# Two-layer streaming encoder step: the convolution's transposes move to another PSUM bank and to other attention units

## The diff under test

The convolution's transposes no longer use `acc`; they are users of bank T, put in its order ahead of the unit's probabilities. They stand in units 23 (tile 0), 24 (tiles 1 and 2), 27 (tile 3) and 28 (tile 4), where they stood in 24 (0, 1), 25 (2, 3) and 26 (4). In unit 23 the transpose stands between the two filler halves, in 24 the two stand on either side of the sample heads, in 27 and 28 between the two matmuls of the embedding. The variance moves from unit 27 to unit 28, after the last tile's statistics, and the five normalisations from units 28 to 31 and the one before to units 29 (two), 30 (two) and 31 (one).

```diff
-BLOCKS = ["u0", "zA", "u1", "ga", "gc", "cv", "pe0", ...]
+BLOCKS = ["u0", "zA", "u1", "ga", "gc", "pe0", ...]
-CONV_OUT = {UNITS - 8: (0, 1), UNITS - 7: (2, 3), UNITS - 6: (4,)}
+CONV_OUT = {UNITS - 9: (0,), UNITS - 8: (1, 2), UNITS - 5: (3,), UNITS - 4: (4,)}
 # order of the shared banks, per unit
                 order["T"].append((l, ("q", h + 1)))
+            order["T"] += [(l, ("cv", t)) for t in CONV_OUT.get(u, ())]
             order["T"].append((l, ("p", NB + u)))
 # TensorE
             def turn_conv(t):
-                pe.wait_ge(acc_drained[t], BLK[l, "cv"])
+                name = ("cv", t)
+                fill_wait(pe, (l, name))
                 pe.wait_ge(conv_done, CONVS * (l + 1))
                 for c in range(4):
-                    last = flip(acc[t][:, P * c:P * (c + 1)], VTv[:, t, c, :])
-                last.then_inc(acc_filled[t], 1)
+                    last = flip(quad(name)[:, c, :], VTv[:, t, c, :])
+                fill_inc(last, (l, name))
                 filler(NB + u, slice(0, 1))
-                filler(NB + u, slice(1, None))
+                embedding = 0 <= u - EMBED < TILES
+                if embedding:
+                    if u == EMBED:
+                        copied_wait(pe, (l, "p2"))
+                    embed(0, u - EMBED, (0,))
                 for t in CONV_OUT.get(u, ())[:1]:
                     turn_conv(t)
+                filler(NB + u, slice(1, None))
                 if u == SAMPLE_HEADS:
                     sample_heads()
+                if embedding:
+                    embed(0, u - EMBED, (1,))
                 for t in CONV_OUT.get(u, ())[1:]:
                     turn_conv(t)
-                if 0 <= u - EMBED < TILES:
-                    if u == EMBED:
-                        copied_wait(pe, (l, "p2"))
-                    embed(0, u - EMBED)
 # ScalarE
-                for t in CONV_OUT.get(u, ()):
-                    act.wait_ge(acc_filled[t], BLK[l, "cv"] + 1)
-                    copy(VT[:, 512 * t:512 * (t + 1)], acc[t][:, :]).then_inc(acc_drained[t], 1)
-                    if u == SAMPLE_HEADS and t == 0:
+                for n, t in enumerate(CONV_OUT.get(u, ())):
+                    if n:
                         filled_wait(act, (l, "oa"))
                         drain_inc(copy(OTOK[:, TILES - 1, :], bank((l, "oa"))[:, :]), (l, "oa"))
+                    name = ("cv", t)
+                    filled_wait(act, (l, name))
+                    drain_inc(copy(VTv[:, t, :, :], quad(name)), (l, name))
                 filler_out(NB + u)
 # VectorE
-                if u == UNITS - TILES - 1:
+                if u == UNITS - 4:
                     norm_of_conv()
-                elif u >= UNITS - TILES:
-                    normed(u - UNITS + TILES)
+                elif u > UNITS - 4:
+                    for t in range(TILES)[2 * (u - UNITS + 3):2 * (u - UNITS + 4)]:
+                        normed(t)
```

More of the change, by code:

```diff
@@ L34 @@
 MAGIC = float(0x5F3759DF)
-BLOCKS = ["u0", "zA", "u1", "ga", "gc", "cv", "pe0", "pe1", "oa0", "oa1", "oc0", "oc1", "pg0", "pg1"]
+BLOCKS = ["u0", "zA", "u1", "ga", "gc", "pe0", "pe1", "oa0", "oa1", "oc0", "oc1", "pg0", "pg1"]
 BLK = {(l, name): l * len(BLOCKS) + i for l in range(DEPTH) for i, name in enumerate(BLOCKS)}
@@ L49, in parts_of @@
     return 1 if b[:2] == "pe" else 2 if b[0] == "o" else 4
-CHUNKS = [(l, b, c) for l in range(DEPTH) for b in BLOCKS if b != "cv" for c in range(parts_of(b))]
+CHUNKS = [(l, b, c) for l in range(DEPTH) for b in BLOCKS for c in range(parts_of(b))]
 CHUNK = {c: j for j, c in enumerate(CHUNKS)}
@@ L1491, in conv_stats @@
             def conv_stats(t):
-                dve.wait_ge(acc_drained[t], BLK[l, "cv"] + 1)
+                copied_wait(dve, (l, ("cv", t)))
                 nc.vector.bn_stats(BN6[:, t, :], VT[:, 512 * t:512 * (t + 1)]).then_inc(stats_ready, 1)
```

## The program it belongs to

```python
q_lat = jnp.einsum('bthn,rhn->bthr', q_nope, w_uk)
o_lat = prompt_attention(q_lat, q_rope, ckv_new, kr_new)   # 8 heads, 4 query blocks of 128
o_a = jnp.einsum('bthr,rhv->bthv', o_lat, w_uv).reshape(b, t, WIDTH_A)
y_a = rmsnorm(o_a * jax.nn.silu(g_a), ln_out_a)

u = u_val * jax.nn.sigmoid(u_gate)
v = causal_dwconv(jnp.concatenate([past, u], axis=1), conv_w, conv_b)   # 31 taps, 512 channels
v = jax.nn.silu(layernorm(v, ln_conv_g, ln_conv_b))
y_c = rmsnorm(v * jax.nn.silu(g_c), ln_out_c)

h = h + jnp.concatenate([y_a, y_c], axis=-1) @ w_out
gate = jax.nn.sigmoid(rmsnorm(h, ln_pg) @ w_pg)
h = h + gate * (p @ w_pe)
```

## Where the time went without the edit

| | |
|---|---|
| time, median of 3 | 826.05 us (825.76 to 826.73) |
| profiled execution: time, span | 826.73 us, 824.9 us |
| TensorE matmuls, busy | 781.3 us, 95% of the span |
| VectorE busy | 567.6 us, 69% |
| ScalarE busy | 411.3 us, 50% |
| chain that ended last | TensorE 82%, ScalarE 8%, VectorE 6% |
| TensorE clock granted, units of both layers | 1.00 where looked at (204 to 296 us) |

### One profiled run, no edit

The page is one execution under the profiler, slowest core; times in us unless marked ns, Lnnn a source line. Parts: engine busy times, 40 slices in busy tenths (PEclk is TensorE's granted clock), DMA queues, the critical chain, the costliest instruction groups (busy, mean ns, idle before and its releaser), DMA issues.

```text
span 824.9 us, 10487 instructions
## 1 busy us (share of the span) xinstructions
PE 781.3 (95%) x3782; PEld 603.7 (73%) x3782; DVE 567.6 (69%) x1093; ACT 411.3 (50%) x944; POOL 54.4 (7%) x94
## 2 busy tenths in 40 slices
PE   6999999999999999999999999999999999999992
PEld 4788777656766578888888878775667656888881
DVE  3327968898994786546462688689999567655455
ACT  3556635553455562353374474556445547233534
POOL 5000123100000220000000011220000000000000
PEclk9999999999999999999999999999999999999996
DMA  9622222110000163322272223120100004342203
GB/s 299 195 73 77 72 67 81 36 52 25 27 1 1 42 201 116 129 77 77 67 253 68 77 72 88 49 70 27 52 27 0 1 9 150 101 128 74 77 1 127
DMA packets 40569, 65.26 MB, mean 79 GB/s; under 512 B 7774, under 2 KB 19898, under 8 KB 40502
## 3 DMA queue, kind: packets, MB, share of 16 engines
q1 hardware_dynamic: 37354, 58.45, 22.1%
q0 software_dynamic: 3104, 6.12, 2.5%
q10 hardware_dynamic: 60, 0.02, 0.0%
HBM read 57.86 MB, written 7.17 MB: 79 GB/s over the span
## 4 chain that ended last, share of the span: by engine, by line
PE 82%; ACT 8%; DVE 6%; issue 1%; DMA 1%; SPq 0%; DVEq 0%; ACTq 0%
PE acc L600 18%; PE acc L602 18%; PE acc L601 18%; PE sharedT L534 4%; PE acc L714 4%; PE sharedO L800 4%; PE sharedT L775 4%; PE sharedS L786 3%; DVE VT L1379 2%; ACT JUNK L949 2%; PE sharedO L534 1%; PE sharedT L769 1%; PE sharedS L534 1%; ACT WHI L953 1%; DVE WLO L1314 1%
## 5 line engine op out<-in xcount | busy, mean ns | idle before, releaser
L600 PE MATMUL acc<-WHI,XHI 128*128 128x512 f32 (+1 forms) x720 | 302.9, 421 | 3.1 <-DVE WLO L1314 2.3
L602 PE MATMUL acc<-WHI,XLO 128*128 128x512 f32 (+1 forms) x720 | 279.1, 388 | 0.0
L601 PE MATMUL acc<-WLO,XHI 128*128 128x512 f32 (+1 forms) x720 | 278.6, 387 | 0.0
L1379 DVE SCALAR_TENSOR_TENSOR VT<-UX,CWT,VT 128x640 f32<-128x640 f32 x240 | 211.8, 883 | 5.2
L1314 DVE SCALAR_TENSOR_TENSOR WLO<-WR,GT,WHI 128x512 fp32r<-128x512 f32 (+1 forms) x144 | 100.1, 737 | 103.0 <-ACT WHI L953 102.9
L600 PEld LDWEIGHTS acc<-WHI,XHI 128*128 128x128 f32 x720 | 136.0, 189 | 41.7 <-issue 15.2
L602 PEld LDWEIGHTS acc<-WHI,XLO 128*128 128x128 f32 x720 | 135.6, 188 | 26.9
L601 PEld LDWEIGHTS acc<-WLO,XHI 128*128 128x128 f32 x720 | 136.2, 189 | 25.5 <-issue 3.8
L953 ACT ACTIVATE WHI<-WR,GT 128x512 fp32r<-128x512 f32 (+1 forms) x144 | 94.9, 710 | 113.8 <-PE acc L602 108.5
L1142 ACT ACTIVATE SB<-SB,NBIAS 128x384 f32<-128x384 f32 (+1 forms) x80 | 45.7, 572 | 26.9 <-DVE NBIAS L1433 26.5
L953 ACT ACTIVATE PT<-sharedT 128x384 f32<-128x384 f32 (+1 forms) x80 | 35.5, 443 | 39.9 <-PE sharedT L534 39.9
(11 more groups left out here) (191 smaller groups left out, 821.4 us busy)
## 6 DMA issues: line engine op xcount, KB each, us to landing
WR<-in_w_in_dram SPq DMA_DIRECT2D x32, 256.0 KB, 3.0
WR<-in_w_in_dram SPq DMA_DIRECT2D x16, 512.0 KB, 3.5
WR<-in_w_out_dram SPq DMA_DIRECT2D x16, 512.0 KB, 3.7
WR<-in_w_pg_dram SPq DMA_DIRECT2D x16, 512.0 KB, 3.5
WR<-in_w_in_dram SPq DMA_DIRECT2D x8, 416.0 KB, 3.3
residual_spill<-H SPq DMA_DIRECT2D x5, 512.0 KB, 3.2
H<-residual_spill SPq DMA_DIRECT2D x10, 256.0 KB, 3.4
H<-in_x_prompt_dram SPq DMA_DIRECT2D x4, 512.0 KB, 8.1
```

Source lines behind the costliest of these rows:

```text
L600: mm(out, hi, w_hi, start=(first and k == 0), stop=False)
L601: mm(out, hi, w_lo, start=False, stop=False)
L602: last = mm(out, lo, w_hi, start=False, stop=(final and k == 1))
L1379: ins = stt(out=out, in0=src, scalar=w, in1=out, op0=ALU.mult, op1=ALU.add)
```

## Timing with the edit

New time over old: 1.0074, so slower.

The changed kernel takes 832.51 us (831.66 to 833.06) against 826.39 us of the kernel before in the same comparison: ratio 1.0074, 95% interval [1.0056, 1.0091], so it is slower by 4.6 to 7.5 us, 6.1 us in the medians. Forecast were 830.2 us and 828.0 to 832.4: the direction is right, but 6.1 us were lost where about 4.2 were forecast.

What follows compares the result with a forecast made beforehand. TensorE was taken to bound the touched units: about 4.2 us of waits added per layer, most of 1.8 us idle gone, last values about 2.1 us later; two layers give 4.2 us, so 830.2 us, range 828.0 to 832.4.

Steps and rivals of the forecast that it cites:

- The main cause: Unit 28: VectorE's 2.9 us variance chain stands behind head 6's output, delaying the mask of unit 30; TensorE stands 1.6 us.
- The second cause: Units 23 and 24: transposes wait for ScalarE to copy probabilities out of bank T, about 0.9 and 0.8 us.
- the half quantum: Unit 23, filler half ahead of the first tile's transpose: starts at 251.05, its six products through at about 251.75.
- The smaller terms: 0.3 us more before the sample heads, for a mask; about 0.6 us in units 25 and 26 on T's copies.
- the credit for idle time: Stages holding units 22 to 28: TensorE idles 0.84 and 0.95 us; at best about 1.8 us per layer, most goes.
- nothing behind the units absorbs the loss: After the last values, about 2.1 us later than before, TensorE is the limit, so the delay stays in each layer.
- The way to a faster kernel: Embedding halves and spacing hide copies, chain ends before scores need it: 1.8 us won per layer, 822.5 us; faster 0.08.

## Looking back

### Why the prediction was right in direction and wrong in size

**The main cause, as predicted: VectorE works on the convolution's variance ahead of a mask that TensorE needs.** The change put the chain of the variance (2.9 us, almost all of it small dependent operations) into unit 28 of the attention's 32 units. There it waits for the output of a head and for the last tile's statistics, and only behind it comes the mask of unit 30. TensorE stood 1.77 us for that mask before the scores of unit 31; forecast were 1.6. With the chain put behind that mask and the normalisations behind the next, and nothing else changed, the kernel took 828.68 us instead of 832.51, and the stretch of the last attention units of a layer (from unit 23 to the last product with the values) shrank by 2.03 of the 3.26 us that the change had added in each layer. This is the larger part of the loss.

The forecast had TensorE ready for those scores at 276.5 and held until 278.1. Counted from the same start of the stretch, the changed kernel has 277.4 and 279.1: both times were about a microsecond too early. Their difference came out because the chain itself waits for TensorE's values (VectorE stood 2.60 us for them), so that both are late together.

**The second cause, also as predicted: the shared PSUM bank T.** Two transposes waited 0.74 and 0.68 us for ScalarE to copy probabilities out of T; forecast were 0.9 and 0.8. For the first, the forecast took the half quantum ahead of it as six products that are through at 251.75. It is three, and in the kernel before they run to 252.00 (251.60 + 0.40 in the lines below), which leaves 0.69 us to the end of the copy at 252.69. With the transposes back in banks of their own, at the new places, the stretch was 1.07 us shorter, with the variance chain in either place. With the chain behind the mask and the transposes in banks of their own, both together, the kernel took 826.73 us, against 826.16 us of the kernel before beside it: the two take back 3.10 of the 3.26 us per layer.

**The smaller terms** came out as follows. Before the sample heads (the attention of the running streams) 0.3 us more were forecast, for a mask that comes later. There 0.14 us lie in the changed kernel and 0.14 us in the kernel before, so nothing was added: that wait passes while TensorE stands for T. It shows, with 1.04 us, when the transposes have banks of their own. In units 25 and 26 0.6 us of waits for copies out of T were forecast, and 0.35 + 0.43 = 0.78 us measured.

**What failed: the credit for idle time that the change would take away.** The new waits were forecast at 4.2 us per layer, and they are 0.74 + 0.68 + 0.35 + 0.43 + 1.77 = 3.97 us. The prediction then said that "most of the 1.8 us of idle time goes" and walked the units to a net loss of 2.1 us per layer. That takes 4.2 - 2.1 = 2.1 us off, more than the 1.8 us that it had itself called the most that can be won. Measured, 0.98 us went, and the net loss is 3.26 us. The 1.8 us were read from two stages (0.84 and 0.95 us idle) cut at round times. The first stage began two units too early. Split at the start of unit 23, the kernel before reads:

```profile
242.80:250.91 8.11, 7.45 (x30) 4.22 (x29) 6.12 (x11) 3.30 (x7) 0.00 (x0) 1.00 0.00 0
250.91:259.00 8.09, 7.91 (x57) 6.55 (x55) 2.47 (x9) 6.24 (x16) 0.00 (x0) 1.00 0.01 2
```

0.66 of the 0.84 us lie ahead of the first instruction that the change moves, and the changed kernel has the same 8.10 - 7.44 = 0.66 us in the like stretch. The other 0.18 us and the 0.95 us of the second stage are, in TensorE's timeline of the kernel before:

```profile
251.60 0.40 PE L602 MATMUL acc<-WHI,XLO 128*128 128x512 f32 x1
...
254.38 0.60 PE L534 MATMUL acc<-IDENT,VT 128*128 128x128 f32 x4
255.12 2.00 PE L815 MATMUL sharedS<-WKV,OL 128*128 128x64 f32 x16
...
262.84 1.98 PE L775 MATMUL sharedT<-CQT,WQ 128*128 128x512 f32 x4 [0.30 <-ACT PT L953]
...
269.91 0.70 PE L786 MATMUL sharedS<-KH,QH 128*128 128x256 f32 x2 [0.64 <-DVE NBIAS L1433]
```

The 0.14 us before the sample heads (254.98 to 255.12) stayed. The 0.30 us for T in unit 26 and the 0.64 us for the mask behind the old place of the variance chain went, with 0.04 us before the values in unit 23: 0.98 us. So 3.97 - 0.98 = 2.99 us is the growth of the idle time (1.82 to 4.81 us). TensorE was besides shown busy 0.27 us longer, which was not in the sum. 2.99 + 0.27 = 3.26 us, twice, is 6.5 us; measured are 6.1 (4.6 to 7.5). With 0.98 us taken off, the prediction's own 4.2 us of waits would have given 3.2 us per layer and 6.4 us in all.

**That nothing behind the units absorbs the loss** came out: from the start of the first layer's stretch to that of the second it is 400.91 us (249.60 to 650.51) instead of 397.67 (250.91 to 648.58), 3.24 us more.

**The way to a faster kernel that the forecast named** supposed that better spacing hides the copies and the chain ends before the scores need it. Spacing hid the transposes of units 27 and 28 and the second one of unit 24, which show no wait for T; it did not hide that of unit 23 and the first of unit 24, and the chain ended 1.77 us late.

### What to carry to other kernels

Before a long chain of small operations is moved on an in-order engine, look at the next operation behind it for which another engine waits, and put the chain behind that one; ahead of it the chain cost 2.0 us per layer more here than behind it. When a shared bank gets another user, price the wait for the copy of the user before by when that copy runs on its own engine, not by how long it takes. And when idle time is counted as gain, cut the stage at the first instruction that the change moves (0.66 of 0.84 us lay ahead of it here), and go through what is left wait by wait: here 0.98 us went, where 2.1 had been taken off.

### What the runs showed of the hardware

With the transposes in banks of their own, the sample heads wait 1.04 us in each layer. In the second layer of the profiled execution TensorE's granted clock then fell, as the busy time by stage shows (the granted clock is the column after the last pair of busy time and count):

```profile
655.00:658.00 3.00, 1.96 (x18) 1.87 (x18) 1.17 (x5) 0.78 (x2) 0.00 (x0) 1.00 0.00 0
658.00:661.00 3.00, 3.00 (x16) 3.00 (x15) 0.23 (x1) 1.77 (x5) 0.00 (x0) 0.51 0.00 0
661.00:664.00 3.00, 2.65 (x9) 0.88 (x9) 1.85 (x5) 1.28 (x4) 0.00 (x0) 0.92 0.00 0
```

The clock went from its full level (2.4 GHz) to half (1.2 GHz) at about 658 us, behind a stretch in which TensorE was busy 1.96 of 3 us, and came back near 661.5 us, when TensorE had been busy throughout since 658 us. The layer's stretch took 35.91 instead of 34.27 us, so the fall cost 1.64 us. In the first layer of the same execution the same wait left the clock at 1.00, and with both edits together, where the wait of 1.04 us stands too, both layers took the same 32.24 us. So such a wait is not followed by a fall each time, and no run shows that it brings the fall about. The mean granted clock of whole executions points that way: it is 0.990 or less in five of the 14 executions of the two kernels with this wait, in one of the 10 with the variance chain alone put behind the masks, and in none of 40 others (25 of the kernel before, 5 of the changed kernel, 10 of the kernel before with the chain moved). The Trainium skill, "TensorE: Matmul & The Clock Gate", Part 1, says that the clock gate has two states, half rate and full rate, and that activity releases the throttle; this trace agrees, with 0.50 to 0.52 per microsecond between 658 and 661 us, 1.00 on either side, and a busy TensorE ahead of the rise.

The twelve operations on 128x5 elements take 0.17 us each and start 0.20 us apart, while the mask on 128x512 takes 0.69: a hundred times the elements for four times the time. The Trainium skill, "VectorE: DVE Perf Modes", section on the TRN2 errata, says that VectorE's operations on SBUF pay a fixed extra cost per instruction. Its formula for additions in fp32, (N + 151)/0.96 ns, which it states for 512 and 2048 elements, would give 162.5 ns for 5 elements as an estimate, and the trace's 0.17 us agrees.
